# Conv taps of four channel chunks divided anew between VectorE, ScalarE with GpSimd, and TensorE, with another order in the output norm

## The chip, the cores and the metric

The kernel runs on one core of one Trainium2 chip. A core has five engines that matter here: TensorE (PE in the rows, its weight loads PEld), VectorE (DVE), ScalarE (ACT), GpSimd (POOL) and SyncE (SP), which only issues transfers. They run their own instruction streams and wait for each other by semaphores. The metric is device time in microseconds (us) of one execution; lower is better.

## The reference, cut to what matters

```python
x = x + HALF * gt1 * _swiglu(_rmsnorm(x, g_ffn1) * (1 + sc1) + sh1, w_ffn1_up, w_ffn1_down)
hm = _rmsnorm(x, g_mix) * (1 + scm) + shm
proj = hm @ w_in                                   # 1024 -> 512 + 512 + 512
a, g, u_pool = proj[..., :D_CONV], proj[..., D_CONV:2 * D_CONV], proj[..., 2 * D_CONV:]
conv_ext = jnp.concatenate([conv_prev, a * jax.nn.sigmoid(g)], axis=1)
v = _depthwise_causal_conv(conv_ext, w_dw, b_dw)   # 31 taps for each of 512 channels
v = jax.nn.silu(_layernorm(v, ln_g, ln_b))         # over the 512 channels
p = _pool_mix(pool_ext, pos0, w_pool, pool_scale)  # trailing means, 4 groups of 128
x = x + gtm * (jnp.concatenate([v, p], axis=-1) @ w_out)
x = x + HALF * gt2 * _swiglu(_rmsnorm(x, g_ffn2) * (1 + sc2) + sh2, w_ffn2_up, w_ffn2_down)
```

All in float32, for 512 prompt tokens and 8 x 8 sample tokens. The nine shifts, scales and gates come from a conditioning vector times `w_ada`. A last RMSNorm follows.

## The kernel before

**Tiling.** Channels lie on the 128 partitions, tokens along the free axis: 576 of them (512 prompt, 64 sample), as two halves of 288. Weights come as units of 128 x 2048 (1 MB), two output tiles each. A product keeps float32 accuracy by three passes over a high and a low part of both operands: ScalarE rounds a unit (`split_hi`, L1137, `w_hi`), GpSimd subtracts (`split_lo`, L2309, `w_lo`), TensorE waits for `w_lo_ready`. Activations are split likewise into `x_hi` and `x_lo`.

**Stages.** The first feed-forward block, the mixer's input units MIX to MIX+5, the output units OUT to OUT+3, the second feed-forward block. Units MIX, +2, +4 and +5 hold the gate and value of conv chunks 0 to 3; MIX+1 and MIX+3 hold the pooling inputs. When a conv unit is done, ScalarE takes the sigmoid (`glu_gate`, L1525) and VectorE multiplies (`glu`, L2193, L2195) into the windows `conv_p` and `conv_s`.

**The convolution.** A tap is a shifted window times a weight for each channel. For chunks 0 to 2 VectorE does all 31 taps, each a prompt and a sample instruction that multiply and add into a running sum in PSUM (L2217, L2220; the first L2207, L2209); the last writes `v`. Chunk 3 (`LAST`) is divided. VectorE does 4 taps as seeds (`last_seeds`, L2239 to L2248) into `last_taps`, which lies in the row name `x_hi_room`. For the next 10 ScalarE writes the scaled window to one of two buffers (`tap_scale`, L1589, L1590, `tap_raw`) and GpSimd adds it to `last_taps` (`add_taps`, L2503). The last 17 are two products each on TensorE (`conv_batch`, L1047, L1049) with a diagonal matrix that ScalarE builds in one of five slots (`diagonal`, L1575). VectorE's stream interleaves the chunks: `glu(2)` stands after tap 26 of chunk 1, `glu(3)` after tap 9 of chunk 2, and the seeds of chunk 3 follow `glu(3)`. At the end VectorE adds the parts of chunk 3 (L2268, L2269).

**The output norm.** TensorE sums `v` over the channels (`ln_sum`, L1061), VectorE subtracts the mean (L2275), ScalarE squares (L1649), VectorE adds three squares (L2283), TensorE sums over the partitions (`token_sums`, L902): first the fourth square, then the sum of the other three. ScalarE takes the root (L1651), VectorE the reciprocal, TensorE spreads it over the partitions (L910), VectorE scales (L2288), ScalarE applies swish and rounds (L1661, L1657), VectorE makes the low part (L2291). Meanwhile TensorE works through unit OUT chunk by chunk (`out_chunk`, L778): chunks 0 to 3 are the pooling half, 4 to 7 the conv half. Conditioning products (`ada_products`, L616, one quarter of a matrix each) and their transposes (`ada_turn`, L626) fill its waits.

**Transfers.** `w_ada` has 36 quarters in three slots; a load waits until the quarter three before it was used (`ada_used`). SyncE and ScalarE issue them in program order with the rest of their streams. The order of everything in this stage is written out by hand in each engine's block.

Of the kernel before, what the change touches and what calls it, by code (L numbers as in the profile page):

```python
# [168 lines left out]
def plain(u):  # L169

    return u - sum(f < u for f in FAST)
# [11 lines left out]
SEED_TAPS = 4  # L183
POOL_TAPS = 10
PE_TAP0 = SEED_TAPS + POOL_TAPS
PE_TAPS = WIDTH - PE_TAP0

# [18 lines left out]
def trunk(nc, x_in, w_units, w_ada, w_pool, vectors, conv_state, pool_state,  # L206
          y_out, conv_p_out, pool_p_out, conv_s_out, pool_s_out):
    ctx = ExitStack()
    with ctx:
# [162 lines left out]
        seed_tap, tap_scaled, pool_tap = sem("seed_tap"), sem("tap_scaled"), sem("pool_tap")  # L372
# [227 lines left out]
        def _(pe):  # L600
# [453 lines left out]
            def ln_sum(c):  # L1054

                if c < CONV_CHUNKS - 1:
                    pe.wait_ge(conv_tap, 2 * WIDTH * (c + 1))
# [15 lines left out]
            conv_batch(1)  # L1073
            conv_batch(2)
            conv_batch(3)
# [17 lines left out]
            spread().then_inc(ln_r_ready, 1)  # L1093
            ada_products(7, 0, 1)
            out_chunk(3)
            ada_turn(6)
            for k in range(GROUPS, KD):
                out_chunk(k)
            ada_products(7, 1, 3)
            unit(OUT + 1, lambda: ada_products(7, 3))  # L1100
# [10 lines left out]
        def _(act):  # L1111
# [350 lines left out]
            def squares(n, first_unit):  # L1462

                for i in range(KD // 2):
                    if i == KD // 2 - 1:
                        load_table(ACT.Sqrt)
                    square(n, 2 * i)
                    if n == 1:
                        if i % 2:
                            ada_copy(3 + i // 2)  # L1470
                        ada_load(ADA_LATE + 2 * i + 3)
                    if i < KD // 2 - 1:
                        square(n, 2 * i + 1)
# [108 lines left out]
            def tap_scale(j):  # L1582

                k = SEED_TAPS + j
                act.wait_ge(tile_read[1], plain(GLU[LAST]) + 1)
                if j >= 2:
                    act.wait_ge(pool_tap, j - 1)
                t, w = by_half(tap_raw[:, j % 2, :]), col(V_WDW + LAST * WIDTH + k)
                nc.scalar.activation(prompt(t), split2(conv_p[:, LAST, k:k + SEQ]), ACT.Copy, scale=w)  # L1589
                nc.scalar.activation(sample(t), split2(conv_s[:, LAST, DEC_BATCH * k:DEC_BATCH * (k + DEC_SEQ)]),  # L1590
                                     ACT.Copy, scale=w).then_inc(tap_scaled, 1)
# [13 lines left out]
            split_hi(MIX + 4)  # L1605
            pool_scale(1)
# [12 lines left out]
            pmix_read(1)  # L1619
            pool_round(3)  # L1620
            pmix_round(0)
            pmix_round(1)
            tap_scale(0)
            tap_scale(1)
# [28 lines left out]
            ada_copy(6)  # L1653
# [16 lines left out]
            ada_last_quarter(8)  # L1670
# [7 lines left out]
        def _(dve):  # L1678
# [364 lines left out]
            def down_and_squares(first_unit, e0, s, n):  # L2043
                for i in range(KD // 2):
                    u = first_unit + i
                    residual(u, 2 * i, 0, e0 - (n - 1) + 2 * i, s)
                    add_square(n, 2 * i)
                    if i < KD // 2 - 1:
                        residual(u, 2 * i + 1, 1, e0 - (n - 1) + 2 * i + 1, s)
                    else:  # L2050
                        last_residual(u, n, s)
                    add_square(n, 2 * i + 1)
                    if n == 1 and i == 1:
                        mod_evacuate(3)
                    if n == 2 and i == 2:
                        mod_evacuate(7)
# [145 lines left out]
            def conv_start(c):  # L2202
                win_p, win_s, w = window(c, 0)
                dve.wait_ge(tile_read[1], plain(GLU[c]) + 1)
                if c:
                    dve.wait_ge(conv_tap, 2 * c * WIDTH)
                nc.vector.tensor_scalar(split2(conv_prompt_ps), win_p, w, col(V_BDW + c), ALU.mult,  # L2207
                                        ALU.add).then_inc(conv_tap, 1)
                nc.vector.tensor_scalar(split2(conv_sample_ps), win_s, w, col(V_BDW + c), ALU.mult,  # L2209
                                        ALU.add).then_inc(conv_tap, 1)  # L2210

            def conv_add(c, k, out_p, out_s):

                done = 2 * (k + c * WIDTH)
# [13 lines left out]
            def conv_end(c, first):  # L2228

                conv_unrolled(c, first, WIDTH - 1)  # L2230
                vc = by_half(v[:, c, :])
                conv_add(c, WIDTH - 1, prompt(vc), sample(vc))

            def last_seeds():
# [6 lines left out]
                for k in range(1, SEED_TAPS):  # L2241
                    t = by_half(last_taps)
# [23 lines left out]
            dve.wait_ge(pool_tap, POOL_TAPS)  # L2266
# [10 lines left out]
            for c in range(1, CONV_CHUNKS - 1):  # L2277
# [15 lines left out]
            mod_evacuate(6)  # L2293
# [12 lines left out]
        def _(pool):  # L2306
# [166 lines left out]
            def window_means(g):  # L2473
# [12 lines left out]
                                        ALU.subtract).then_inc(pooled_ready, 1)  # L2486
                pool.wait_ge(pooled_hi_ready, g + 1)
# [10 lines left out]
            def add_taps(first, last):  # L2498

                for j in range(first, last):  # L2500
                    pool.wait_ge(tap_scaled, j + 1)
                    pool.wait_ge(*((pool_tap, j) if j else (seed_tap, 2 * SEED_TAPS)))
                    nc.gpsimd.tensor_tensor(last_taps[:], last_taps[:], tap_raw[:, j % 2, :], ALU.add).then_inc(pool_tap, 1)  # L2503

            split_lo(MIX + 3, 1)
# [4 lines left out]
            window_means(1)  # L2510
# [3 lines left out]
            window_means(2)  # L2514
            window_means(3)
            pmix_low(0)
            pmix_low(1)
            add_taps(0, 3)
            pmix_low(2)
            add_taps(3, POOL_TAPS)  # L2520
            split_lo(OUT, 0)
            pmix_low(3)
            pool.wait_ge(ln_sq_added, CONV_CHUNKS - 2)
# [118 lines left out]
```

## Time and profile before

| | us |
|---|---|
| median of 3 runs (lowest, highest) | 995.83 (995.28, 996.75) |
| the profiled execution | 994.56 |
| its span, first to last instruction | 992.7 |
| TensorE busy in the span | 978.7 (99%) |
| VectorE, GpSimd, ScalarE busy | 676.8, 611.0, 539.4 |
| mean granted TensorE clock | 0.997 of full speed |

The profile is of one execution. Times in its rows count from the start of the span; 1.9 us of the device time lie outside it. The mixer stands between about 425 and 600 us. The granted clock is a share of 2.4 GHz.

### The profile page before, as it was taken

Reading aid. Unit: us, or ns where it says so; the run is one execution under the profiler, and the core shown is the slowest. Engines: PE = TensorE matmul, PEld = TensorE weight load, DVE = VectorE, ACT = ScalarE, POOL = GpSimd, SP = SyncE. Lnnn points to the kernel's source line nnn. Section 1 sums busy time; section 2 is a strip of 40 time slices with the busy share of each in tenths; the row PEclk is TensorE's granted clock in tenths of the full one; section 3 lists DMA queues with packets and bytes.
Section 4 is the critical chain, followed back from the end, with each engine's and each line's share of the span. In section 5 each row is a group of like instructions: output and inputs, shape, how many; then the busy total and the mean of one; then the engine's idle time right before and its main releaser. Section 6 shows DMA issues by size and latency. Waiting matters only on the chain.

```text
span 992.7 us, 20132 instructions
## 1 busy us (share of the span) xinstructions
PE 978.7 (99%) x7589; PEld 940.5 (95%) x7589; DVE 676.8 (68%) x1391; ACT 539.4 (54%) x1000; POOL 611.0 (62%) x529
## 2 busy tenths in 40 slices
PE   9999999999999999999999999999999999999997
PEld 7899999999999998889986998999999999999996
DVE  3787766676666644369996547976666776667676
ACT  5756554566554542373265436665545665555663
POOL 3267676677676563346887143677666676767773
PEclk9999999999999999999999999999999999999998
DMA  9922322232224328745213622223222232223222
GB/s 371 369 85 89 124 85 86 85 117 97 85 86 169 129 86 292 268 162 211 86 34 155 271 96 76 86 86 120 92 87 86 100 114 86 86 91 123 86 86 96
DMA packets 22717, 127.52 MB, mean 128 GB/s; under 512 B 4192, under 2 KB 7392, under 8 KB 8032
## 3 DMA queue, kind: packets, MB, share of 16 engines
q1 hardware_dynamic: 19744, 105.28, 29.3%
q10 hardware_dynamic: 2880, 20.97, 5.6%
q8 instruction: 61, 1.00, 0.4%
q14 instruction: 32, 0.26, 0.1%
HBM read 123.06 MB, written 3.19 MB: 127 GB/s over the span
## 4 chain that ended last, share of the span: by engine, by line
PE 94%; POOL 2%; DVE 1%; ACT 1%; issue 1%; DMA 0%; DVEq 0%; POOLq 0%; ACTq 0%
PE tile_a L805 23%; PE tile_b L805 23%; PE ada_ps L805 18%; PE tile_a L640 8%; PE tile_b L640 7%; PE tile_a L778 3%; PE ada_ps L616 2%; PE tile_b L778 2%; PE tile_a L972 1%; PE tile_b L661 1%; POOL x_hi_room L2503 1%; PE ada_ps L984 1%; PE stat_ps L902 1%; PE tile_a L1047 1%; PE tile_a L690 1%
## 5 line engine op out<-in xcount | busy, mean ns | idle before, releaser
L2351 POOL TENSOR_TENSOR w_lo<-w_raw,w_hi 128x512 fp32r<-128x512 f32 (+1 forms) x177 | 225.5, 1282 | 92.5 <-ACT w_hi L1161 92.5
L2351 POOL TENSOR_TENSOR w_lo<-s_raw,w_hi 128x512 fp32r<-128x512 f32 (+1 forms) x118 | 152.6, 1294 | 73.5 <-ACT w_hi L1161 73.4
L1161 ACT ACTIVATE w_hi<-w_raw 128x512 fp32r<-128x512 f32 (+1 forms) x177 | 109.5, 620 | 64.7 <-PE ada_ps L805 52.5
L805 PE MATMUL tile_a<-x_hi,w_hi 128*128 128x288 f32 x400 | 117.8, 295 | 0.1
L805 PE MATMUL tile_a<-x_hi,w_lo 128*128 128x288 f32 x400 | 117.7, 294 | 0.0
L805 PE MATMUL tile_b<-x_hi,w_lo 128*128 128x288 f32 x400 | 117.7, 294 | 0.0
L805 PE MATMUL tile_b<-x_hi,w_hi 128*128 128x288 f32 x400 | 117.7, 294 | 0.0
L805 PE MATMUL tile_a<-x_lo,w_hi 128*128 128x288 f32 x400 | 117.7, 294 | 0.0
L805 PE MATMUL tile_b<-x_lo,w_hi 128*128 128x288 f32 x400 | 117.7, 294 | 0.0
L2309 POOL TENSOR_TENSOR w_lo<-w_raw,w_hi 128x2048 fp32r<-128x2048 f32 x13 | 59.9, 4606 | 78.7 <-ACT w_hi L1137 75.7
L805 PE MATMUL ada_ps<-x_hi,w_hi 128*128 128x288 f32 x320 | 94.2, 294 | 0.0
L805 PE MATMUL ada_ps<-x_hi,w_lo 128*128 128x288 f32 x320 | 94.1, 294 | 0.0
L805 PE MATMUL ada_ps<-x_lo,w_hi 128*128 128x288 f32 x320 | 94.1, 294 | 0.0
L2389 POOL TENSOR_TENSOR h_lo<-sq,h_hi 128x288 fp32r<-128x288 f32 x76 | 62.4, 840 | 46.1 <-ACT h_hi L1236 46.1
L805 PEld LDWEIGHTS tile_a<-x_hi,w_hi 128*128 128x128 f32 x400 | 75.1, 188 | 0.3 <-issue 0.3
L805 PEld LDWEIGHTS tile_b<-x_hi,w_hi 128*128 128x128 f32 x400 | 75.1, 188 | 0.0
L805 PEld LDWEIGHTS tile_b<-x_hi,w_lo 128*128 128x128 f32 x400 | 75.1, 188 | 0.0
L805 PEld LDWEIGHTS tile_a<-x_hi,w_lo 128*128 128x128 f32 x400 | 75.1, 188 | 0.0
L805 PEld LDWEIGHTS tile_a<-x_lo,w_hi 128*128 128x128 f32 x400 | 75.1, 188 | 0.0
L805 PEld LDWEIGHTS tile_b<-x_lo,w_hi 128*128 128x128 f32 x400 | 75.1, 188 | 0.0
L1161 ACT ACTIVATE w_hi<-s_raw 128x512 fp32r<-128x512 f32 (+1 forms) x118 | 73.1, 620 | 0.8 <-PE tile_a L805 0.8
L1161 ACT ACTIVATE w_hi<-stat_ps 128x512 fp32r<-128x512 f32 (+1 forms) x118 | 64.0, 589 | 11.9 <-PE tile_a L805 6.2
(346 smaller groups left out, 2972.6 us busy)
## 6 DMA issues: line engine op xcount, KB each, us to landing
w_raw<-w_units SPq DMA_DIRECT2D x78, 1024.0 KB, 4.8
ada_lo<-w_ada SPq DMA_DIRECT2D x16, 1024.0 KB, 7.9
ada_lo<-w_ada ACTq DMA_DIRECT2D x14, 1024.0 KB, 7.2
ada_hi<-w_ada ACTq DMA_DIRECT2D x6, 1024.0 KB, 6.4
x<-x_in SPq DMA_DIRECT2D x4, 576.0 KB, 5.6
y_out<-x SPq DMA_DIRECT2D x8, 288.0 KB, 2.5
x_lo_room<-conv_state SPq DMA_DIRECT2D x1, 480.0 KB, 11.1
conv_s_out<-x_lo_room SPq DMA_DIRECT2D x1, 480.0 KB, 4.8
```

Of the source, the lines that this page charges most:

```text
L616: mm = pe.matmul(ada_bank(s)[32 * g:32 * g + 32, 0:ADA_N], cond_of(k), ada_slot(a)[:, kk, ADA_N * g:ADA_N * (g + 1)], start=(k == 0), stop ...
L640: mm = pe.matmul(ps[:, h, 0:HALF], w_block(w, w_slot, block_col), r(k, h), start=(first and n == 0), stop=(last and n == 2))
L661: mm = pe.matmul(tile_b[:, h, 0:HALF], w_block(w, u % 2, block(1, k)), t(k, h), start=(k == 0 and i == 0), stop=(k == kc - 1 and i == 2))
L690: mm = pe.matmul(ps[:, h, 0:HALF], w, h_slot(r, k, s), start=(k == 0 and i == 0), stop=(k == n - 1 and i == 2))
L778: mm = pe.matmul(tiles[t][:, h, 0:HALF], w_block(w, u % 2, up_block(t, k)), r(k, h), start=(k == 0 and n == 0), stop=(k == KD - 1 and n == 2))
L805: mm = pe.matmul(ps, slot(w, i)[:, P * k:P * (k + 1)], r, start=(first and n == 0 and k == 0), stop=(n == 2 and k == kc - 1), skip_group_c ...
L902: mm = pe.matmul(out[:, j:j + 1], part[:, begin:begin + P], ones[:, 0:1], start=(first and j == 0), stop=(last and j == TOKEN_BLOCKS - 1))
L972: pe.transpose(tiles[t][:, 0, 0:P], ident[:], ident[:])
L1161: nc.scalar.activation(slot(w_hi, i, wide(u)), source, ACT.Copy).then_inc(ready, 1)
L2309: nc.gpsimd.tensor_tensor(w_unit(w_lo, side), raw_unit(side), w_unit(w_hi, side).bitcast(F32), ALU.subtract).then_inc(w_lo_ready, 1)
L2351: return nc.gpsimd.tensor_tensor(slot(w_lo, i, n), raw, slot(w_hi, i, n).bitcast(F32), ALU.subtract)
L2389: nc.gpsimd.tensor_tensor(h_slot(h_lo, kk, x_slot), t1_raw[:, n - 1, :], h_slot(h_hi, kk, x_slot).bitcast(F32), ALU.subtract).then_inc(ht_ ...
```

## The change

It moves taps. In chunks 0, 1 and 2 the last 5, 3 and 4 taps leave VectorE: ScalarE writes the first of them straight into `v` (`tap_begin`), scales the rest into `tap_raw`, GpSimd adds them into `v`, and VectorE adds its own sum from PSUM to that at the end (`conv_end`). In chunk 3 VectorE takes 9 taps in place of 4, ScalarE and GpSimd 8 in place of 10 (GpSimd makes 7 additions and an eighth for the seeds), TensorE 14 in place of 17. GpSimd's additions of the earlier chunks stand between its steps of the pooling. In the output norm VectorE adds all four squares, so one `token_sums` goes; GpSimd's split of unit OUT+1 waits for that third addition; the two conditioning products and the transpose of matrix 6 stand later on TensorE. In the norm loop of ScalarE, the split of the next weight unit stands ahead of the copy of matrix 7, and the last quarter is loaded before the last square.

```diff
-SEED_TAPS = 4
-POOL_TAPS = 10
-PE_TAP0 = SEED_TAPS + POOL_TAPS
+SEED_TAPS = 9
+POOL_TAPS = (5, 3, 4, 8)
+FIRST_POOL_TAP = tuple(WIDTH - n for n in POOL_TAPS[:LAST]) + (SEED_TAPS,)
+ADDED_TAPS = [(c, k) for c in range(CONV_CHUNKS)
+              for k in range(FIRST_POOL_TAP[c] + 1, FIRST_POOL_TAP[c] + POOL_TAPS[c])]
+PE_TAP0 = SEED_TAPS + POOL_TAPS[LAST]
...
@@ TensorE, output norm
-            pe.wait_ge(ln_sq_ready, CONV_CHUNKS)
-            token_sums(sums_ps, four[-1], True, False)
-            ada_products(6, 3)
-            pe.wait_ge(ln_sq_added, CONV_CHUNKS - 2)
-            token_sums(sums_ps, acc, False, True).then_inc(ln_var_mm, 1)
+            pe.wait_ge(ln_sq_added, CONV_CHUNKS - 1)
+            token_sums(sums_ps, acc, True, True).then_inc(ln_var_mm, 1)
...
@@ ScalarE
+            def tap_begin(c):
+                act.wait_ge(tile_read[1], plain(GLU[c]) + 1)
+                scaled_window(pool_sum(c), c, FIRST_POOL_TAP[c], tap_begun)
...
+            tap_begin(2)
+            tap_scale(6, 7)
             pool_scale(2)
...
@@ VectorE
             def conv_end(c, first):
-                conv_unrolled(c, first, WIDTH - 1)
+                conv_unrolled(c, first, FIRST_POOL_TAP[c])
                 vc = by_half(v[:, c, :])
-                conv_add(c, WIDTH - 1, prompt(vc), sample(vc))
+                dve.wait_ge(pool_tap, added_before(c + 1))
+                nc.vector.tensor_tensor(prompt(vc), prompt(vc), split2(conv_prompt_ps), ALU.add).then_inc(conv_tap, 1)
+                nc.vector.tensor_tensor(sample(vc), sample(vc), split2(conv_sample_ps), ALU.add).then_inc(conv_tap, 1)
...
@@ GpSimd
+            def add_seeds():
+                pool.wait_ge(pool_tap, len(ADDED_TAPS))
+                pool.wait_ge(seed_tap, 2 * SEED_TAPS)
+                nc.gpsimd.tensor_tensor(last_taps, last_taps, v[:, LAST, :], ALU.add).then_inc(seeds_added, 1)
...
-            pool.wait_ge(ln_sq_added, CONV_CHUNKS - 2)
+            pool.wait_ge(ln_sq_added, CONV_CHUNKS - 1)
```

VectorE at the end of the convolution, before: the last tap of chunk 2 into `v`, the parts of chunk 3, the subtraction of the mean, the sum of squares.

```order
L2217 SCALAR_TENSOR_TENSOR v<-conv_p,vec,ada_ps 128x2x256 [waits conv_tap]
L2220 SCALAR_TENSOR_TENSOR v<-x_lo_room,vec,ada_ps 128x2x32 [waits conv_tap]
L2268 TENSOR_TENSOR v<-x_hi_room,tile_a 128x2x256 [waits pool_tap,diag_used]
L2269 TENSOR_TENSOR v<-x_hi_room,tile_a 128x2x32
L2275 SCALAR_TENSOR_TENSOR v<-stat_ps,v 128x576 [waits ln_sum_done]
L2275 SCALAR_TENSOR_TENSOR v<-stat_ps,v 128x576 x3
L2283 TENSOR_TENSOR mean_ab<-full 128x576 [waits pooled_lo_ready,ln_sq_ready]
L2283 TENSOR_TENSOR mean_ab<-mean_ab,sq 128x576 [waits ln_sq_added,ln_sq_ready]
```

The same place now.

```order
L2240 SCALAR_TENSOR_TENSOR ada_ps<-conv_p,vec,ada_ps 128x512 [waits conv_tap]
L2243 SCALAR_TENSOR_TENSOR ada_ps<-x_lo_room,vec,ada_ps 128x64 [waits conv_tap]
L2258 TENSOR_TENSOR v<-v,ada_ps 128x2x256 [waits conv_tap,pool_tap]
L2260 TENSOR_TENSOR v<-v,ada_ps 128x2x32 [waits conv_tap]
L2296 TENSOR_TENSOR v<-x_hi_room,tile_a 128x2x256 [waits seeds_added,diag_used]
L2297 TENSOR_TENSOR v<-x_hi_room,tile_a 128x2x32
L2303 SCALAR_TENSOR_TENSOR v<-stat_ps,v 128x576 [waits ln_sum_done]
L2303 SCALAR_TENSOR_TENSOR v<-stat_ps,v 128x576 x3
L2311 TENSOR_TENSOR mean_ab<-full 128x576 [waits pooled_lo_ready,ln_sq_ready]
L2311 TENSOR_TENSOR mean_ab<-mean_ab,sq 128x576 [waits ln_sq_added,ln_sq_ready] x2
```

A pair of additions stands between the last tap and the parts of chunk 3, and there is one more addition of squares. Between `glu(3)` and this place VectorE has 4 seeds and 20 steps of chunk 2 and its last before, 9 seeds and 17 steps of chunk 2 now.

ScalarE after the conv half of the output norm, before: it loads two quarters, squares two chunks of the residual, then copies matrix 7 and only then splits unit OUT+2.

```order
L1661 ACTIVATE sq<-v,vec 128x576 [waits ln_scaled]
L1657 ACTIVATE x_hi<-sq 128x576 [waits vmix_full]
L1119 DMA ada_lo<-w_ada 128x2048 [waits ada_used] x2
L1266 ACTIVATE sq<-x 128x576 [waits x_ready] x2
L1128 ACTIVATE ada_rows<-ada_ps 128x256 [waits ada_turned,ada_used]
L1119 DMA ada_lo<-w_ada 128x2048 [waits ada_used]
L1137 ACTIVATE w_hi<-w_raw 128x2x1024 [waits tile_b_done,w_raw_ready0]
L1266 ACTIVATE sq<-x 128x576 [waits sq_used,x_ready] x2
```

The same place now.

```order
L1679 ACTIVATE x_hi<-sq 128x576 [waits vmix_full]
L1133 DMA ada_lo<-w_ada 128x2048 [waits ada_used]
L1142 ACTIVATE ada_rows<-ada_ps 128x256 [waits ada_turned,ada_used]
L1133 DMA ada_lo<-w_ada 128x2048 [waits ada_used] x2
L1280 ACTIVATE sq<-x 128x576 [waits x_ready] x2
L1151 ACTIVATE w_hi<-w_raw 128x2x1024 [waits tile_b_done,w_raw_ready0]
L1142 ACTIVATE ada_rows<-ada_ps 128x256 [waits ada_turned,ada_used]
L1133 DMA ada_lo<-w_ada 128x2048 [waits ada_used]
```

The split (`w_hi`) stands ahead of the copy of matrix 7 (the second `ada_rows`); the first `ada_rows` is the copy of matrix 6, which stood ahead of the swish before.

## Rows read from the trace of the kernel before

**Rows 1.** The page: busy time, and the chain that ended last by engine.
```profile
PE 978.7 (99%) x7589; PEld 940.5 (95%) x7589; DVE 676.8 (68%) x1391; ACT 539.4 (54%) x1000; POOL 611.0 (62%) x529
...
PE 94%; POOL 2%; DVE 1%; ACT 1%; issue 1%; DMA 0%; DVEq 0%; POOLq 0%; ACTq 0%
```

**Rows 2.** Chain of waits, 500 to 625 us: start, duration, engine, tile, line.
```profile
534.25 2.73 PE ada_ps L616 x48
...
540.34 1.01 PE stat_ps L902 x10
...
557.07 6.56 PE tile_a L640 x48
...
567.13 4.59 POOL w_lo L2309
```

**Rows 3.** Timeline of VectorE, 505 to 533 us: start, duration, instruction [idle before].
```profile
509.39 0.69 DVE L2193 TENSOR_TENSOR conv_p<-sil,tile_b 128x512 f32<-128x512 f32 x1 [0.67 <-PE tile_b L640]
...
511.21 0.75 DVE L2246 SCALAR_TENSOR_TENSOR tile_b<-conv_p,vec,tile_b 128x512 f32<-128x512 f32 x1
...
513.76 0.75 DVE L2217 SCALAR_TENSOR_TENSOR ada_ps<-conv_p,vec,ada_ps 128x512 f32<-128x512 f32 x1
...
530.76 0.75 DVE L2217 SCALAR_TENSOR_TENSOR v<-conv_p,vec,ada_ps 128x512 f32<-128x512 f32 x1
531.61 0.69 DVE L2268 TENSOR_TENSOR v<-x_hi_room,tile_a 128x512 f32<-128x512 f32 x1
532.21 0.22 DVE L2269 TENSOR_TENSOR v<-x_hi_room,tile_a 128x64 f32<-128x64 f32 x1
```

**Rows 4.** Timeline of TensorE, 494 to 535 us, the products around the convolution.
```profile
494.58 0.43 PE L640 MATMUL tile_b<-x_hi,w_lo 128*128 128x288 f32 x2
...
530.15 4.10 PE L1061 MATMUL stat_ps<-v,ones 128*128 128x288 f32 x16
```

**Rows 5.** TensorE by line, 505 to 560 us: busy us, mean ns | idle.
```profile
L1047 PE MATMUL tile_a<-conv_p,x_hi_room 128*128 128x512 f32 x34 | 18.4, 623 | 0.4 <-DVE x_lo_room L2195 0.2
```

**Rows 6.** Timeline of GpSimd, 440 to 625 us: last additions and splits.
```profile
520.00 10.72 POOL L2503 TENSOR_TENSOR x_hi_room<-x_hi_room,tap_raw 128x576 f32<-128x576 f32 x7
530.68 4.54 POOL L2309 TENSOR_TENSOR w_lo<-w_raw,w_hi 128x2048 fp32r<-128x2048 f32 x1
535.18 1.42 POOL L2495 TENSOR_TENSOR x_lo<-full,x_hi 128x576 fp32r<-128x576 f32 x1
```

**Rows 7.** Timeline of ScalarE, 440 to 625 us: squares, copy, split.
```profile
536.63 1.26 ACT L1649 ACTIVATE full<-v 128x576 f32<-128x576 f32 x2 [5.87 <-POOL x_lo L2495]
...
564.69 0.38 ACT L1128 ACTIVATE ada_rows<-ada_ps 128x256 f32<-128x256 f32 x1 [5.92 <-PE ada_ps L616]
...
565.14 1.92 ACT L1137 ACTIVATE w_hi<-w_raw 128x2048 fp32r<-128x2048 f32 x1
```

**Rows 8.** Timeline of TensorE, 554 to 620 us: OUT+2 starts, last low product.
```profile
571.77 0.54 PE L640 MATMUL tile_a<-x_hi,w_hi 128*128 128x288 f32 x2 [0.62 <-POOL w_lo L2309]
...
618.74 0.47 PE L778 MATMUL tile_a<-x_lo,w_hi 128*128 128x288 f32 x2
```

**Rows 9.** Timeline of TensorE's weight loads, 601 to 620 us.
```profile
605.50 0.59 PEld L616 LDWEIGHTS ada_ps<-ada_lo,cond 128*32 128x32 f32 x16 [0.63 <-DMA ada_lo<-w_ada]
```

**Rows 10.** Timeline of GpSimd, 601 to 620 us.
```profile
616.68 1.93 POOL L2330 TENSOR_TENSOR x_lo<-hm_odd,x_hi 128x576 fp32r<-128x576 f32 x1 [1.50 <-ACT x_hi L1328]
```

**Rows 11.** Warm-up products by stretch: length, PE busy, PEld busy, clock, DMA, GB/s.
```profile
5.00:6.00 1.00, 1.00 (x6) 1.00 (x6) 1.00 1.05 410
6.00:7.00 1.00, 1.00 (x8) 1.00 (x7) 1.00 1.05 433
7.00:8.00 1.00, 1.00 (x12) 1.00 (x11) 1.00 1.00 410
```

**Rows 12.** All engines by stretch: length, PE, PEld, DVE, ACT, POOL, clock, DMA.
```profile
985.50:986.00 0.50, 0.43 (x3) 0.14 (x2) 0.50 (x3) 0.04 (x1) 0.00 (x0) 1.00 0.85 304
...
986.30:986.40 0.10, 0.00 (x0) 0.00 (x0) 0.10 (x2) 0.07 (x1) 0.00 (x0) 0.50 1.02 369
```

More of the change, by code:

```diff
@@ L182, with added_before, conv_steps_before @@
 LAST = CONV_CHUNKS - 1
-SEED_TAPS = 4
-POOL_TAPS = 10
-PE_TAP0 = SEED_TAPS + POOL_TAPS
+SEED_TAPS = 9
[4 more added lines that the diff above has]
+PE_TAP0 = SEED_TAPS + POOL_TAPS[LAST]
 PE_TAPS = WIDTH - PE_TAP0
+def added_before(c):
+    return sum(POOL_TAPS[:c]) - c
+def conv_steps_before(c):
+    return sum(WIDTH + 1 - n for n in POOL_TAPS[:c])
 Y_POOL = (KD - 2, KD - 1)
@@ L1072, in _ @@
             pool_product(3)
-            conv_batch(1)
-            conv_batch(2)
-            conv_batch(3)
+            for b in range(1, -(-PE_TAPS // DIAGONALS)):
+                conv_batch(b)
             pe.wait_ge(pmix_full, GROUPS)
@@ L1580, in diagonals, with scaled_window, tap_scale @@
                     diagonal(n)
[L1582 to L1591, printed above, removed]
+            def scaled_window(out, c, k, done):
+                t, w = by_half(out), col(V_WDW + c * WIDTH + k)
+                nc.scalar.activation(prompt(t), split2(conv_p[:, c, k:k + SEQ]), ACT.Copy, scale=w)
+                nc.scalar.activation(sample(t), split2(conv_s[:, c, DEC_BATCH * k:DEC_BATCH * (k + DEC_SEQ)]),
+                                     ACT.Copy, scale=w).then_inc(done, 1)
+            def tap_begin(c):
+                act.wait_ge(tile_read[1], plain(GLU[c]) + 1)
+                scaled_window(pool_sum(c), c, FIRST_POOL_TAP[c], tap_begun)
+            def tap_scale(first, last):
+                for n in range(first, last):
+                    if n >= 2:
+                        act.wait_ge(pool_tap, n - 1)
+                    scaled_window(tap_raw[:, n % 2, :], *ADDED_TAPS[n], tap_scaled)
             glu_gate(0)
@@ L1597, in _ @@
             nc.scalar.activation(wp_hi[:], wp_raw[:], ACT.Copy).then_inc(wp_hi_ready, 1)
+            tap_begin(0)
+            tap_scale(0, 2)
             pool_input(0)
+            tap_scale(2, 4)
             pool_input(1)
@@ L1605, in _ @@
             split_hi(MIX + 4)
+            tap_begin(1)
+            tap_scale(4, 6)
             pool_scale(1)
@@ L1622, in _ @@
             pmix_round(1)
-            tap_scale(0)
-            tap_scale(1)
+            tap_begin(LAST)
+            tap_scale(9, 11)
             pmix_read(2)
@@ L2054, in down_and_squares @@
                         mod_evacuate(3)
+                    if n == 2 and i == 0:
+                        mod_evacuate(6)
                     if n == 2 and i == 2:
@@ L2212, in conv_add @@
             def conv_add(c, k, out_p, out_s):
[L2214 removed]
+                done = 2 * (k + conv_steps_before(c))
                 win_p, win_s, w = window(c, k)
@@ L2276, in _ @@
                                                ALU.add).then_inc(ln_centred, 1)
-            for c in range(1, CONV_CHUNKS - 1):
+            for c in range(1, CONV_CHUNKS):
                 dve.wait_ge(ln_sq_ready, c + 1)
@@ L2498, in add_taps @@
             def add_taps(first, last):
[L2500 to L2503, printed above, removed]
+                for n in range(first, last):
+                    c = ADDED_TAPS[n][0]
+                    pool.wait_ge(tap_scaled, n + 1)
+                    pool.wait_ge(*((tap_begun, c + 1) if n == added_before(c) else (pool_tap, n)))
+                    t = pool_sum(c)
+                    nc.gpsimd.tensor_tensor(t, t, tap_raw[:, n % 2, :], ALU.add).then_inc(pool_tap, 1)
+            def add_seeds():
+                pool.wait_ge(pool_tap, len(ADDED_TAPS))
+                pool.wait_ge(seed_tap, 2 * SEED_TAPS)
+                nc.gpsimd.tensor_tensor(last_taps, last_taps, v[:, LAST, :], ALU.add).then_inc(seeds_added, 1)
+            add_taps(0, 4)
             split_lo(MIX + 3, 1)
```

70 lines of the change are left out of this document (37 added, 33 removed).

## The prediction

> **What bounds the kernel now.** I read the page first: TensorE is busy for 99% of the span and makes 94% of the chain that ended last [rows 1]. So an edit counts only by the work that it takes from TensorE or by the waits of TensorE that it makes or ends. Then I followed the chain through the mixer, 500 to 625 us [rows 2], and at each place that the diff touches I looked at who is last.
>
> At the end of the convolution two engines finish together. TensorE's 17 taps took 18.4 us [rows 5], and the products that sum `v` over the channels (`ln_sum`) follow from 530.15 to 534.25 us [rows 2, 4]. Those are 16 products, four a chunk, so 4.10 / 4 = 1.025 us a chunk, and chunk 2 is wanted at 530.15 + 2.05 = 532.2. VectorE writes the last of chunk 2 at 531.7 (it starts `v`'s prompt half at 530.76, and adds chunk 3 from 531.61 to 532.43) [rows 3]. Chunk 2 has 0.5 us to spare, chunk 3 0.8 us. TensorE is the bound there by half a microsecond: the reader should see that a saving on TensorE alone is lost at once if VectorE isn't quicker too.
>
> All times below are made against the profiled execution of 994.56 us (span 992.7 and 1.9 outside it). It lies 1.27 below the median of 995.83; a difference found in the one is added to the other.
>
> **TensorE's taps.** 18.4 / 17 = 1.08 us a tap; three fewer are -3.25 us. Its taps end at 530.15 - 3.25 = 526.9 (526.6 with the small waits for ScalarE's diagonals that go with them) and `ln_sum` of chunks 0 and 1 runs to about 528.7.
>
> **VectorE, chunks 0 and 1.** Twelve taps leave VectorE in all, at a step of (530.76 - 513.76) / 20 = 0.85 us [rows 3]. But `glu(1)`, `glu(2)` and `glu(3)` stand in its stream behind products of TensorE, and an engine that waits for TensorE can't hand a saving on. Before, `glu(3)` started at 509.39 after an idle time of only 0.67 us, released by TensorE's `tile_b` [rows 3]; the unit's products don't come earlier, since TensorE is full there. Unit MIX+4's last product ended at 494.58 + 0.43 = 495.01 [rows 4], so `glu(2)` can't start before 495.1; what follows it up to `glu(3)` (one tap and the closing pair of chunk 1, the first ten taps of chunk 2) ends near 506.3. VectorE then waits some 3 us for `glu(3)`. What the earlier chunks save is spent in these waits.
>
> **VectorE after `glu(3)`.** This is what decides. Before: 4 seeds and 21 steps of chunk 2, 25 x 0.85, from 510.36 (one step ahead of the seed of 511.21) to 531.61 [rows 3]. Now 9 seeds and 17 steps, 26 x 0.85, to 532.46, and then a new pair of additions (`conv_end`). No such pair with `v` and PSUM stands in the trace; the parts of chunk 3, an SBUF and a PSUM operand too, took 532.43 - 531.61 = 0.82 us [rows 3], and I take that. The bounds are 0.69, the prompt addition alone, and 1.0. So `v` of chunk 2 is there at 533.28, that of chunk 3 at 534.10. `ln_sum` of chunk 2 starts near 533.35, all ends near 535.40 against 534.25: **+1.15 us**, and TensorE stands still from 528.7 to 533.35, 4.7 us. The 3.25 us saved are all inside that wait; four taps that left chunk 2 were paid back by five more seeds and a pair.
>
> **ScalarE and GpSimd.** They take 1 us or so a tap in parallel, beside VectorE. GpSimd's additions took 10.72 / 7 = 1.53 us each [rows 6]. Those for chunks 0 and 1 fall into waits ahead of the splits of MIX+3 and MIX+5, by my count of its stream with 0.1 to 0.8 us to spare, and the weights of the next unit are wanted much later. `tap_begin(2)` blocks ScalarE until `glu(2)` is done, near 496; behind it stand the pooling's scale, the split of unit OUT (to about 501) and the diagonals; the first consumer that could be late is TensorE's pooling product at 515.7, and that input is ready near 510. GpSimd's seven additions of chunk 3 and the one for the seeds run from 514.1 to 527.6, well before VectorE asks at 533.3. Its split of unit OUT+1 then goes from 527.6 to 532.2 instead of 530.68 to 535.2, and the pooling's low part that follows (1.42 us) ends near 533.6 [rows 6]. The squares, which waited for that low part before (5.87 us idle) [rows 7], now wait for the mean only. Cost of all this: 0; if a piece is late, up to 1 us, by the length of one addition.
>
> **Output norm.** One `token_sums` goes: -1.01 us [rows 2]. The third addition of squares on VectorE is done near 540.7 and TensorE arrives at 541.5: 0.8 us of cover, the 48 conditioning products and the pooling half of unit OUT. The transpose of matrix 6 changes its place and two switches between products of other shapes go, -0.2. So unit OUT+1 starts at 557.07 [rows 2] + 1.15 - 1.01 - 0.2 = about 557.0: **-0.05**.
>
> **The split of unit OUT+2.** TensorE waited 0.62 us for `w_lo` at 571.77 [rows 8]. The chain behind it: the copy of matrix 7 at 564.69, the split on ScalarE at 565.14 and 1.92 us long, GpSimd's 4.59 us from 567.13 [rows 2, 7]. With the split ahead of the copy it can start when the third unit's buffer is free, near 558.7, and GpSimd ends near 565.3, 6 us before it is wanted: **-0.62**. What is late next there: nothing that I find within 5 us. The copy of matrix 7 waits up to 1.9 us behind that split and has more than 15 us until its use.
>
> **The last quarter's load.** TensorE's weight loads waited 0.63 us for that transfer at 605.50 [rows 9]. The load is now issued one square earlier, so this wait ends. But the first unit of the second feed-forward block then meets its own inputs: the last low part on GpSimd runs 616.68 to 618.61 [rows 10] and its product starts 618.74 [rows 8], 0.13 us later. Nothing in the change makes the norm quicker. I take **-0.03**, with bounds 0 and -0.6.
>
> **Sum without the clock:** -0.05 - 0.62 - 0.03 = -0.7, and -0.65 with 0.05 for small waits: 995.83 - 0.65 = 995.2.
>
> **The clock.** The 4.7 us pause is of a kind that the trace before doesn't have after its start. It has two neighbours. At the end of the program the granted clock stood at 1.00 up to 986.3 and then at 0.50, which is 1.2 GHz in place of 2.4 [rows 12]; TensorE's last product there had ended 0.36 us before, and the 4 us ahead of that held only small products. So a fall follows soon on thin work. At the program's start TensorE ran 6 to 8 warm-up products a microsecond up to about 6.7 us, 4.5 us after its first at 2.16, and 12 after it [rows 11] (the clock's column shows 1.00 in both, so the count is the better witness): half pace lasted about 4.5 us. A fall during the pause would therefore slow work for at most 4.5 us: 4.5 x (1 - 7 / 12) = 1.9 us lost. The price of the pause's fall is thus 0 (none comes) to 1.9; I take 1.3, since some of the slow time can pass in the pause itself or in short waits after it, where it costs nothing.
>
> The Trainium skill, page "TensorE: Matmul & The Clock Gate", section "Why this matters for your kernels", says the same in a rule: pauses between bursts of products bring TensorE back to the low clock. By that rule the fall happens; the end of this trace agrees with it, and no run here shows a pause of this length in mid-program. Without the rule the sum would be 995.2, with it 996.5.
>
> **The rivals.**
> A. The pause, and the clock falls (likeliest): 995.2 + 1.3 = 996.5; its own range 995.8 to 997.4. For: both neighbours in [rows 11, 12]. Chance 0.50.
> B. The pause, but the clock stays at 1.00: 995.2, range 994.6 to 995.9. For: the pause is short beside the mixer and the work before it is dense. Chance 0.29.
> C. VectorE isn't last: its steps get shorter or `glu(3)` comes earlier, and part of TensorE's 3.25 us reaches the end: 995.83 - 3.25 - 1.01 - 0.2 - 0.62 = 990.8 if all of it does, and 993.0, midway to B, if half does. Against: the step was 0.85 us wherever I looked, and `glu(3)` is tied to TensorE [rows 3]. Chance 0.06.
> D. Slower: the clock falls and the low level lasts twice as long, since the stretch after the pause (norm, waits, small conditioning products) is itself thin: 2 x 1.9 = 3.8 us lost, 995.2 + 3.8 = 999.0. It decides from some 6 us at the low clock after `ln_sum` resumes. Against: at the start 4.5 us were enough, for: there the products were back to back. Chance 0.11.
> E. The change doesn't do what it says: the early taps of ScalarE and GpSimd delay a split or the pooling by one addition or two (1.5 to 3 us) ahead of `glu(3)`, and the whole mixer shifts: 995.2 + 2.5 = 997.7. Chance 0.04.
>
> **The numbers.** I predict A's 996.5 us. The range of 8 in 10 runs from B's lower part, 994.4, to 998.2, past A's upper end. A difference under 0.2%, 2.0 us, can't be told from none: the same lies between 993.84 and 997.82. C gives 0.06 faster, and a little of B's lower edge 0.01; D, E's upper half and the top of A give 0.15 slower; the rest, 0.78, is the same.
>
> **What would show it.** In the trace of the changed kernel: TensorE idle for about 4.7 us before the third chunk of `ln_sum`, with VectorE as releaser; taps ended near 526.6; VectorE idle near 3 us before `glu(3)`, and the closing pair at 532.5; `ln_sum` ended near 535.4; unit OUT+1 starting near 557.0 (by A, near 558.3); no wait ahead of OUT+2; the granted clock between 529 and 540, which tells A from B and D. Wrong would be: a pause under 3 us (VectorE's count), a start of OUT+1 off by over 1 us with the clock at 1.00 (the norm), or a shift that is already there at `glu(3)` (E).

## The result, and the profile after

| | before | changed |
|---|---|---|
| median of 20 runs each, us | 995.94 | 998.88 |
| lowest, highest, us | 994.79, 998.85 | 996.92, 1000.39 |
| ratio, 95% interval | | 1.0022 [1.0015, 1.0029] |
| profiled execution, us | 994.56 | 1000.39 |
| mean granted clock of it | 0.997 | 0.990 |

The changed kernel is slower by 0.22%, 2.2 us, where +0.7 us was forecast: on the median of 995.83 that is 998.0, just inside the range of 994.4 to 998.2. The interval of the ratio makes it 997.3 to 998.7. The two medians lie further apart, 2.9 us, since the changed kernel's times stand in two groups (nine from 996.9 to 998.2, eleven from 998.9 to 1000.4) and the median falls in the upper one; the means are 2.3 us apart. The profiled execution is the slowest of the 20, so its span of 998.6 us can't be set against the 992.7 us of before. Part of the difference is there before the change begins. The two `glu(3)` rows are the fixed points:

The timeline of VectorE in the changed kernel, `glu(3)` (start, duration, line, instruction, idle before and its releaser), and then the last step of chunk 2, the closing pair and the parts of chunk 3.

```profile
512.10 0.69 DVE L2216 TENSOR_TENSOR conv_p<-sil,tile_b 128x512 f32<-128x512 f32 x1 [3.05 <-PE tile_b L657]
...
534.32 0.74 DVE L2240 SCALAR_TENSOR_TENSOR ada_ps<-conv_p,vec,ada_ps 128x512 f32<-128x512 f32 x1
...
535.17 0.68 DVE L2258 TENSOR_TENSOR v<-v,ada_ps 128x512 f32<-128x512 f32 x1
...
535.90 0.68 DVE L2296 TENSOR_TENSOR v<-x_hi_room,tile_a 128x512 f32<-128x512 f32 x1
536.50 0.21 DVE L2297 TENSOR_TENSOR v<-x_hi_room,tile_a 128x64 f32<-128x64 f32 x1
```

`glu(3)` starts 2.71 us later than in [rows 3], after the 3 us of idle time that the prediction looked for. A shift at this place was one of the prediction's signs of being wrong (case E), but it doesn't come from the change. Two places on TensorE ahead of all changed code show it, small products at 38 us and the norm's spreading over the partitions ahead of the mixer. Of each pair of rows the first is from the timeline of before and the second from that of the changed kernel.

```profile
38.09 0.61 PE L993 MATMUL ada_ps<-x_hi_room,ada_rows 128*128 128x9 f32 x4 [0.50 <-ACT ada_rows L1498]
40.32 0.61 PE L1010 MATMUL ada_ps<-x_hi_room,ada_rows 128*128 128x9 f32 x4 [0.51 <-ACT ada_rows L1511]
...
424.60 0.80 PE L910 MATMUL stat_ps<-ident,rms 128*128 128x128 f32 x5
427.30 0.80 PE L927 MATMUL stat_ps<-ident,rms 128*128 128x128 f32 x5
```

Of the shift, 2.23 us are there at 40.32 us and 2.70 at 427.30; from that row to `glu(3)` it is 84.79 us before and 84.80 now (84.78 to 84.84 in the eight kernels below), so up to `glu(3)` the change costs nothing. Where the 0.5 us between 40 and 427 us come from stays open. The 2.2 us come from the program's start:

The busy time of all engines by stretch, near the start of the changed kernel (length, PE, PEld, DVE, ACT, POOL, granted clock, DMA share, GB/s).

```profile
12.00:13.00 1.00, 0.37 (x4) 0.13 (x2) 0.90 (x2) 0.82 (x2) 0.00 (x0) 1.00 0.98 418
16.00:17.00 1.00, 1.00 (x14) 0.42 (x7) 0.00 (x0) 1.00 (x2) 0.00 (x0) 0.68 1.00 418
17.00:18.00 1.00, 1.00 (x6) 1.00 (x6) 0.19 (x1) 1.00 (x3) 0.87 (x1) 0.50 1.02 418
```

TensorE ran out of warm-up products at 12.4 us and waited 0.91 us for VectorE; the clock was at 0.50 from about 16.4 to 19.8 us. The traces of E2, E4, E6 and E8 below show a like wait and a like stretch between 11 and 20 us, those of E1, E3, E5 and E7 don't, with the same code at the start. It belongs to the run, not to the change. So all distances from here on are counted from `glu(3)` of the same trace, up to unit OUT+1, and on to the first product behind the first unit of the second feed-forward block (called FFN2 here).

The timeline of TensorE in the changed kernel, the sums of `v` over the channels (L1078) and the conditioning products behind them.

```profile
529.21 2.16 PE L1078 MATMUL stat_ps<-v,ones 128*128 128x288 f32 x8
536.04 4.21 PE L1078 MATMUL stat_ps<-v,ones 128*128 128x288 f32 x8 [4.68 <-DVE v L2260]
540.18 3.67 PE L633 MATMUL ada_ps<-ada_lo,cond 128*32 128x256 f32 x48
```

What was one block of 16 products [rows 4] is now two of 8, with a pause of 4.68 us whose releaser is the closing pair of VectorE (L2260). Eight products took 2.16 us ahead of the pause and 4.21 us behind it. The stretches tell why:

The same kernel by stretch, same columns.

```profile
531.00:532.00 1.00, 0.37 (x2) 0.00 (x0) 1.00 (x4) 0.00 (x0) 1.00 (x1) 1.00 0.00 0
...
535.00:536.00 1.00, 0.00 (x0) 0.00 (x0) 1.00 (x5) 0.00 (x0) 1.00 (x1) 0.59 0.00 0
536.00:537.00 1.00, 0.96 (x2) 0.81 (x3) 0.71 (x2) 0.00 (x0) 0.07 (x1) 0.50 0.00 0
...
541.00:542.00 1.00, 1.00 (x16) 0.50 (x12) 1.00 (x3) 0.86 (x2) 0.00 (x0) 0.50 0.00 0
542.00:543.00 1.00, 1.00 (x24) 0.56 (x20) 1.00 (x3) 1.00 (x2) 0.00 (x0) 0.99 0.00 0
```

The column before the DMA share is the granted clock. It falls to 0.50, which is 1.2 GHz, at about 535.2 us, 0.9 us before TensorE resumes, and is back at 2.4 GHz at 542.0: 6.8 us, six of them with TensorE busy. The executions without a trace agree: the mean granted clock was 0.990 to 0.994 in all 20 of the changed kernel, and 0.992 to 0.998 in the 35 of the kernel before that ran beside E1 (6.8 us at half the clock take 0.0034 off the mean).

The chain of the changed kernel (start, duration, engine, tile, line), which answers to [rows 2], and the FFN2 row in the chain of before.

```profile
536.04 4.21 PE stat_ps L1078 x8
540.25 3.60 PE ada_ps L633 x48
...
562.98 6.37 PE tile_a L657 x48
...
576.87 6.32 PE tile_a L657 x48
...
624.83 6.60 PE tile_a L657 x48
```

```profile
620.04 6.61 PE tile_a L640 x48
```

The same 48 products took 2.73 us before and 3.60 now. Unit OUT+2 follows at 576.87 with no wait in front of it; GpSimd and ScalarE, which stood in the chain between the two units before, are gone from it.

### The profile page after: what moved, and what is told of

It reads as the page before. It is cut to its first block, busy times and chain, and to the rows that moved or that the text cites. A ratio compares the mean times of both kernels' runs of the same rounds, so it can differ in the third digit from the quotient of the medians.

```text
span 998.6 us, 20108 instructions
## 1 busy us (share of the span) xinstructions
PE 979.8 (98%) x7567; PEld 941.0 (94%) x7567; DVE 670.0 (67%) x1384; ACT 545.5 (55%) x1017; POOL 620.2 (62%) x536
## 4 chain that ended last, share of the span: by engine, by line
PE 92%; DVE 4%; issue 1%; ACT 1%; DMA 1%; POOL 0%; POOLq 0%; SPq 0%; DVEq 0%; ACTq 0%
PE tile_a L822 23%; PE tile_b L822 23%; PE ada_ps L822 18%; PE tile_a L657 8%; PE tile_b L657 7%; PE tile_a L795 3%; PE ada_ps L633 3%; PE tile_b L795 2%; PE tile_b L678 1%; DVE ada_ps L2240 1%; PE ada_ps L1001 1%; PE stat_ps L919 1%; DMA x<-x_in 1%; DVE tile_b L2274 0%; PE stat_ps L1078 0%
```

## The experiments

Every kernel was run beside the kernel before. Ratios are to those runs. "To OUT+1" and "to FFN2" are the distances from `glu(3)` in its trace.

| kernel | ratio, 95% interval | to OUT+1 | to FFN2 | against before |
|---|---|---|---|---|
| before | | 47.68 | 110.65 | |
| changed | 1.0022 [1.0015, 1.0029] | 50.88 | 112.73 | +2.08 |
| E1 pause filled | 0.9994 [0.9983, 1.0004] | 48.52 | 110.41 | -0.24 |
| E2 13 steps ahead | 0.9971 [0.9959, 0.9983] | 45.46 | 107.35 | -3.30 |
| E3 6 seeds | 0.9982 [0.9971, 0.9992] | 46.30 | 108.53 | -2.12 |
| E4 orders alone | 0.9983 [0.9973, 0.9993] | 47.11 | 109.01 | -1.64 |
| E5 13 steps, 8 seeds | 0.9959 [0.9943, 0.9975] | 44.61 | 106.71 | -3.94 |
| E6 pause 3.8 us | 1.0005 [0.9994, 1.0016] | 50.08 | 112.00 | +1.35 |
| E7 pause 3.0 us | 0.9990 [0.9980, 1.0000] | 47.94 | 109.83 | -0.82 |
| E8 taps alone | 1.0053 [1.0032, 1.0074] | 51.55 | 114.69 | +4.04 |

The last column, from one trace each, agrees with every ratio inside its interval (2.08 / 996 is 0.21%, 3.94 / 996 is 0.40%). So no ratio needs a difference outside `glu(3)` to FFN2 to explain it.

**E1, the pause filled.** Is it the pause that brings the low clock?

```diff
-            for c in range(CONV_CHUNKS - 1):
-                ln_sum(c)
+            ln_sum(0)
+            ln_sum(1)
+            keep_warm(1, 50)
+            ln_sum(2)
```

> The changed kernel with 50 transposes of 128 columns on TensorE between the second and the third chunk of the channel sums, which is where TensorE stood still for 4.68 us. They take some 4.2 us at 12 a microsecond and end before VectorE delivers chunk 2, so nothing is delayed. Theory (the pause lets the clock fall, and products behind it run at 1.2 GHz): granted clock 1.00 throughout 525 to 560 us; from glu(3) to the start of unit OUT+1 47.9 us in place of 50.9; time 3 us below the changed kernel in the mean of its profile, about 995 us. Rival (the low clock comes from something else, or the products behind the pause are slow for want of data): the distance stays near 50.9 us and the time at 998 to 999 us.

The timeline of TensorE in E1, and the stretch in which the clock was low in the changed kernel.

```profile
529.39 5.62 PE L989 MATMUL tile_b<-ident 128*128 128x128 f32 x50
534.85 2.11 PE L1078 MATMUL stat_ps<-v,ones 128*128 128x288 f32 x8
536.89 2.80 PE L633 MATMUL ada_ps<-ada_lo,cond 128*32 128x256 f32 x48
```

```profile
535.00:536.00 1.00, 1.00 (x6) 0.79 (x5) 0.00 (x0) 0.00 (x0) 0.00 (x0) 1.00 0.00 0
536.00:537.00 1.00, 1.00 (x8) 0.51 (x11) 0.01 (x1) 0.00 (x0) 0.00 (x0) 1.00 0.00 0
```

With work that computes nothing in the pause the clock stays at 1.00, and the same eight products take 2.11 us instead of 4.21, the 48 behind them 2.80 instead of 3.67. The distance to OUT+1 is 2.4 us shorter than in the changed kernel, and the ratio 0.9994 in place of 1.0022. The theory holds. The expected 47.9 us became 48.5, since I had mispriced the filling: 50 transposes took 5.5 us, not 4.2, and chunk 2 (ready at 534.2) waited 0.7 us for them. The wrong price comes from a misread count, told in the section on the prediction.

**E2, three more steps of chunk 2 ahead of `glu(3)`.** Is it VectorE's order that makes the pause?

```diff
-            conv_unrolled(2, 1, 10)
+            conv_unrolled(2, 1, 13)
             glu(3)
             last_seeds()
-            conv_end(2, 10)
+            conv_end(2, 13)
```

> The changed kernel with three more taps of chunk 2 ahead of glu(3) on VectorE (13 instead of 10 steps), into the wait of about 3 us that VectorE has there. Theory (the order of VectorE behind glu(3) makes the pause): VectorE ends 3 x 0.85 = 2.55 us earlier, the pause shrinks from 4.7 to 2.1 us and the channel sums end 2.55 us earlier; if the clock stays up for the shorter pause, glu(3) to OUT+1 is 50.9 - 2.55 - 3.0 = 45.3 us and the time about 993.3 us; if it falls just the same, 48.3 us and 996 us. Rival (VectorE doesn't wait ahead of glu(3), or what GpSimd brings is last): no gain, 998 to 999 us.

The timelines of VectorE and of TensorE in E2, and one stretch behind the pause.

```profile
510.86 0.69 DVE L2216 TENSOR_TENSOR conv_p<-sil,tile_b 128x512 f32<-128x512 f32 x1 [0.49 <-PE tile_b L657]
```

```profile
532.26 2.21 PE L1078 MATMUL stat_ps<-v,ones 128*128 128x288 f32 x8 [2.13 <-DVE v L2260]
534.40 2.80 PE L633 MATMUL ada_ps<-ada_lo,cond 128*32 128x256 f32 x48
```

```profile
534.00:535.00 1.00, 1.00 (x14) 0.43 (x17) 0.50 (x1) 0.00 (x0) 0.86 (x1) 1.00 0.00 0
```

VectorE's wait ahead of `glu(3)` shrinks from 3.05 to 0.49 us, `glu(3)` comes no later (84.80 us behind the spreading row in both), and the pause shrinks by the same 2.55 us to 2.13. The clock holds. 45.46 us against the expected 45.3. Moving two numbers turns the change from 2.2 us slower into some 3 us faster.

**E3, TensorE's old share back.** Do the early taps on ScalarE and GpSimd cost anything?

```diff
-SEED_TAPS = 9
+SEED_TAPS = 6
```

(with the diagonals 14 to 16 behind the thirteenth on ScalarE)

> The changed kernel with 6 seeds on VectorE and 17 taps on TensorE in chunk 3 instead of 9 and 14 (ScalarE and GpSimd keep 8), so TensorE has its old share again while chunks 0 to 2 are still helped. Theory: VectorE is done 2.55 us earlier, TensorE 3.25 us later, no pause over 1 us is left, the clock stays at 1.00; channel sums end 0 to 0.3 us after those of the kernel before, and the new norm order and the earlier split give their 1.0 + 0.2 + 0.6 + 0.5 us: 993.5 us. Rival (ScalarE and GpSimd pay for the early taps): channel sums end over 1 us later than before, 995 us or more.

The timeline of TensorE in E3.

```profile
530.19 4.10 PE L1078 MATMUL stat_ps<-v,ones 128*128 128x288 f32 x16
```

The sums are one block again, 20.35 us behind `glu(3)` (509.84), against 530.15 - 509.39 = 20.76 before. The early taps cost TensorE nothing. The kernel is 0.18% faster than the one before, 1.8 us where 2.0 to 2.3 were expected.

**E4, the new orders alone.** What are they worth without any tap moved?

```diff
-            token_sums(sums_ps, four[-1], True, False)
-            ada_products(6, 3)
-            pe.wait_ge(ln_sq_added, CONV_CHUNKS - 2)
-            token_sums(sums_ps, acc, False, True).then_inc(ln_var_mm, 1)
+            pe.wait_ge(ln_sq_added, CONV_CHUNKS - 1)
+            token_sums(sums_ps, acc, True, True).then_inc(ln_var_mm, 1)
...
+                    if first_unit + i + 2 < UNITS and i < KD // 2 - 1:
+                        split_hi(first_unit + i + 2)
                     if n == 2 and i == 0:
                         ada_copy(7)
                         ada_load(ADA_QUARTERS * 8 + 2)
-                    if first_unit + i + 2 < UNITS and i < KD // 2 - 1:
-                        split_hi(first_unit + i + 2)
```

(and, not shown, the third addition on VectorE, the later places of matrix 6, the earlier load of the last quarter and GpSimd's wait, all as in the change)

> The kernel before with the new orders alone: one sum over the partitions in the output norm after three additions of squares, the products and the transpose of matrix 6 later, the split of unit OUT+2 ahead of the copy of matrix 7, the last quarter loaded ahead of the last square. No tap moves. Theory: -1.0 for the sum over the partitions, -0.6 for the wait ahead of OUT+2, -0.5 for the last quarter: 993.7 us, 2 us below the kernel before. Rival (the third addition is late, or the last quarter's wait is taken up by the norm's own inputs): -0.6 to -1.2 us only.

The chain of E4, units OUT+1 and OUT+2 and the first products of OUT+3.

```profile
557.98 6.37 PE tile_a L640 x48
564.35 1.00 PE ada_ps L616 x16
565.35 6.53 PE tile_b L640 x48
571.88 6.32 PE tile_a L640 x48
```

-1.64 us to FFN2, 0.17%: under the 2.1 us expected and over the rival's 0.6 to 1.2. Up to OUT+1 it is only -0.57 us: the sum over the partitions starts 541.96 - 535.65 = 6.31 us behind the conditioning products, and 6.00 in E3, so TensorE waits 0.3 us for the third addition of squares here. (GpSimd, with its ten old additions, ends the low part that the squares wait for only at 538.1 us.) Behind OUT+1 it is -1.07 us. How that is made is told below.

**E5, both remedies.** Which is the best division by this reading?

```diff
-SEED_TAPS = 9
+SEED_TAPS = 8
...
-            conv_unrolled(2, 1, 10)
+            conv_unrolled(2, 1, 13)
```

(`conv_end(2, 13)` and a diagonal more, as in E2 and E3)

> The changed kernel with both remedies: 13 steps of chunk 2 ahead of glu(3), and 8 seeds on VectorE with 15 taps on TensorE in chunk 3. VectorE needs 8 + 14 steps and the pair behind glu(3), 3.4 us less than the changed kernel, TensorE one tap more, 1.08 us. Theory (VectorE's order alone sets the end of the convolution): no pause over 0.5 us, from glu(3) to the start of unit OUT+1 45.5 - 0.8 = 44.6 us, time 0.8 us below the kernel with 13 steps alone, some 4 us (0.4%) below the kernel before. Rival (with VectorE early, GpSimd's eighth addition or the squares are last): 45.5 us or more, no gain over 13 steps alone.

The timeline of TensorE in E5.

```profile
529.30 2.16 PE L1078 MATMUL stat_ps<-v,ones 128*128 128x288 f32 x8
531.65 2.21 PE L1078 MATMUL stat_ps<-v,ones 128*128 128x288 f32 x8 [0.20 <-DVE v L2261]
```

Both engines end together, 0.20 us apart, and OUT+1 starts 44.61 us behind `glu(3)`, as expected. By its distance this is the fastest kernel of the study, and 0.41% below the one before, 4.1 us; its ratio and E2's overlap in their intervals. Of the 3.94 us to FFN2 the new orders alone make 1.64 (E4). That leaves some 2.3 for the division of the taps, a difference of two traces and not a run of its own.

**E6 and E7, a shorter pause.** One and two steps moved ahead of `glu(3)`:

```diff
-            conv_unrolled(2, 1, 10)
+            conv_unrolled(2, 1, 11)
```

(12 in E7, and `conv_end` from the same number)

> The changed kernel with 11 steps of chunk 2 ahead of glu(3) instead of 10: the pause of TensorE becomes 4.68 - 0.85 = 3.8 us. Theory (a pause pays by its length and by a fall of the clock that comes only from some length on): either 50.9 - 0.85 = 50.0 us from glu(3) to OUT+1 with 1.2 GHz behind the pause, or 50.9 - 0.85 - 3.0 = 47.0 us with 2.4 GHz throughout. It fell at 4.7 and held at 2.1 us; this tells in which half the point lies. Rival (the low clock costs in proportion to the pause): 3.0 x 3.8 / 4.7 = 2.4 us lost, 49.5 us.

> The same with 12 steps ahead of glu(3): the pause becomes 3.0 us. Theory: 46.2 us from glu(3) to OUT+1 where the clock holds, 49.2 us where it falls. Rival (in proportion): 1.9 us lost, 48.1 us.

The timelines of TensorE: first E6, then E7, and stretches of E7.

```profile
535.03 4.21 PE L1078 MATMUL stat_ps<-v,ones 128*128 128x288 f32 x8 [3.83 <-DVE v L2260]
```

```profile
532.48 3.22 PE L1078 MATMUL stat_ps<-v,ones 128*128 128x288 f32 x8 [2.99 <-DVE v L2260]
```

```profile
531.00:532.00 1.00, 0.00 (x0) 0.00 (x0) 1.00 (x3) 0.00 (x0) 1.00 (x1) 1.00 0.00 0
533.00:534.00 1.00, 1.00 (x4) 0.73 (x4) 0.15 (x2) 0.00 (x0) 1.00 (x1) 0.76 0.00 0
534.00:535.00 1.00, 1.00 (x3) 0.67 (x2) 0.00 (x0) 0.00 (x0) 0.21 (x1) 0.50 0.00 0
...
536.00:537.00 1.00, 1.00 (x16) 0.49 (x12) 1.00 (x2) 0.42 (x1) 0.00 (x0) 0.53 0.00 0
```

At 3.8 us the clock falls and costs in full: 50.08 us, as the theory had it for a fall. At 3.0 us neither case of the theory came: the clock falls after TensorE has resumed, at about 533.5, and only until 536.9, 3.4 us. 47.94 us is the proportional rival's figure (48.1), but E6 speaks against proportion (49.5 expected of it, 50.08 measured), and so does E2, whose pause of 2.1 us would have lost 1.4 us by it and lost nothing. What fits all traces is a fall that comes in two sizes, 6.8 us low (changed, E6, E8) or 3.4 us (E7). What decides between them isn't shown: E7 is one trace, and the mean clocks of its ten executions run from 0.992 to 0.997, so they need not all be like it.

**E8, the taps alone**, with the orders of the kernel before (the reverse of E4's edit on the changed kernel).

> The changed kernel's taps with all the orders of the kernel before: two sums over the partitions, the old places of matrix 6, the split of OUT+2 behind the copy of matrix 7, the last quarter's load at its old place. Theory (parts add up): it loses what the orders alone gained, 1.6 us, so 2.1 + 1.6 = 3.7 us over the kernel before, about 0.4% slower, with the pause of 4.7 us and 1.2 GHz behind it. Rival (the pause hides a part of the old norm's costs, or the old orders wait less with it): 2.5 us over or less.

The timeline of TensorE in E8.

```profile
535.57 4.21 PE L1078 MATMUL stat_ps<-v,ones 128*128 128x288 f32 x8 [4.67 <-DVE v L2260]
```

+4.04 us to FFN2 where +3.7 was expected, and a ratio of 1.0053. By the traces the parts add up within 0.4 us; the ratio, of four executions, gives 5.3 us with an interval of 3.2 to 7.4. Either way the taps, as they are divided, are the losing part.

## Why the prediction was right, and where its sizes were off

The range held, 998.0 inside 994.4 to 998.2, but that it held is in part luck: the interval reaches to 998.7. "The same", under 2.0 us of difference, was given 0.78, and 2.2 us is 0.2 us past its edge on the slow side. Case A's own range, 995.8 to 997.4, was missed by 0.6 us. What was forecast rightly is the mechanism: a pause of TensorE for VectorE, and a fall of the clock in it. OUT+1 was to start 48.9 us behind `glu(3)` by case A and started 50.88. Step by step, from `glu(3)` on:

- **VectorE decides behind `glu(3)`: right.** 26 steps and a pair were to deliver chunk 2 23.9 us behind `glu(3)` (533.28 - 509.39); it was 23.94 until TensorE started on it. The pause was forecast as 4.7 us and was 4.68. The sums were to end 1.15 us later than before; without the clock it is 1.29 (28.15 - 24.86 = 3.29, less the clock's 2.00), since eight products that start anew take 2.21 us (E2, E5), not half of 4.10.
- **Savings of chunks 0 to 2 lost in waits for TensorE: right.** The idle time ahead of `glu(3)` was 3.05 us, forecast some 3. E2 shows that it could be used.
- **ScalarE and GpSimd at no cost: right.** E3's sums start no later than before.
- **Output norm: -1.2 forecast, -0.96 measured** (21.86 us from the end of the sums to OUT+1, with the clock's 0.87 taken off, against 22.82). The term of 1.01 us for the sum over the partitions alone would account for it; nothing is left that shows the 0.2 for fewer switches.
- **Split of OUT+2: -0.62 forecast, about -1.08 measured** from OUT+1 to the norm behind it, with E4 the same. The wait of 0.62 us [rows 8] went, and two things beside it that I had not counted: the 48 products behind the wait took 6.59 us before and 6.32 now (-0.27), and OUT+1's own went from 6.56 [rows 2] to 6.37 (-0.19).
- **Last quarter's load: -0.03 forecast, -0.04 measured** (597.05 to 620.04 before, 601.88 to 624.83 now). The wait of [rows 9] is gone, and the norm's own low parts take its place, as the prediction said.
- **The clock: +1.3 forecast, +2.87 measured.** This is the term that was mis-sized. The price is (4.21 - 2.21) + (3.60 - 2.73) us. I had bounded it by 4.5 us at the low level, from the program's start [rows 11], and a slowing of 5 parts in 12: 1.9 us at most, less what would pass in the pause. Both factors were too small. The low level lasted 6.8 us here, 6.0 of them with TensorE busy; the fall came so late in the pause that only 0.85 us of it passed there. And what ran in it ran at about half the pace: dense products of 288 columns, eight of them, took 4.21 us in place of 2.21. The 5 parts in 12 came from a misread count. A stretch counts every product that reaches into it, so in a stretch of 1 us the two at its ends are counted in the neighbours too; longer stretches of the warm-up products in the trace of before (length, PE, PEld, clock, DMA share, GB/s) show it:

```profile
2.00:6.66 4.66, 4.50 (x21) 4.50 (x22) 1.00 1.00 345
7.00:12.00 5.00, 5.00 (x48) 5.00 (x47) 1.00 1.02 428
```

That is 21 products in 4.5 us, under 5 a microsecond, and then between 9 and 10, where I read 7 and 12. Case D, "the low level lasts twice as long", is nearer to what came than case A: its own sign, some 6 us at the low clock after `ln_sum` resumes, is met by the 6.0 us. Its price of 3.8 us was too high by 0.9; A's 1.3 was too low by 1.6.

The Trainium skill's rule (page "TensorE: Matmul & The Clock Gate", section "Why this matters for your kernels"), that pauses between bursts bring the low clock, is what this case shows: no fall in the trace with a pause of 2.1 us, falls in those with 3.0, 3.8 and 4.7 us.

The sum of the measured terms is 1.29 - 0.96 - 1.08 - 0.04 + 2.87 = +2.08 us, against +2.2 by the ratio. Without the clock it would have been -0.79, forecast as -0.65. So what turned a small gain into a loss is the fall of the clock that its pause brought, which the sum of busy times can't show. The change gains 0.3% with three more steps of VectorE put where VectorE was waiting (E2).

## What to carry to other kernels

When work is taken from TensorE, count when the engine that it then waits for is done, from the last point at which that engine itself waits for TensorE: only what stands behind that point matters. In these traces a pause of TensorE of 3.0 to 4.7 us cost its own length and then 1.6 to 2.9 us of slow products behind it: the change saved 3.25 us of taps and paid 4.68 + 2.87 us. Before dividing work anew, look for idle time of the busy engine just ahead of its last wait: moving three steps there was worth 5.4 us to FFN2 (112.73 - 107.35), more than the 3.3 us that the kernel gained in all with it. And take the pace of products from a long stretch: in a stretch of 1 us the products that reach over its ends spoil the count.

## What the runs showed of the hardware

- The granted clock fell 3.0 to 4.0 us after TensorE's last product ahead of the pause: 3.8 us in the changed kernel (531.37 to 535.2), 3.0 in E6 (531.2 to 534.2), 3.2 in E8, and 4.0 in E7, where that was 1 us after TensorE had resumed. A pause can thus slow work that begins before the clock falls.
- The low level lasted 6.8 us (changed, E6, E8) or 3.4 us (E7) in mid-program, no other length, with TensorE fully busy behind the pause.
- A short wait can come before a fall too. At the program's start TensorE waited 0.55 to 1.17 us between its warm-up products and twenty products of one column (changed, E2, E4, E6, E8), and 3.4 to 4.0 us after the wait began the clock fell for 3.4 us. The same twenty products with no wait ahead of them brought no fall (before, E1, E3, E5, E7). A wait of 2.1 us in mid-program, with denser work around it, brought none either (E2), so the length of a pause alone doesn't tell.
- A product group costs more where it starts anew: eight products of 288 columns took 2.21 us behind a wait, 2.16 behind products of another kind and 4.10 / 2 = 2.05 as half of one block. A unit's 48 products took 6.59 us behind the 0.62 us wait, 6.56 with no wait behind conditioning products (OUT+1 before) and 6.32 behind a unit's other tile.
- Fifty transposes of 128 columns took 5.5 us in mid-program, 0.11 us each. The warm-up products at full clock at the start ran at the same pace, 48 in 5 us.
